# Five edits to an eight-core encoder-layer kernel: warm-up length, order of halo scores and weighted sums, last down product, final norm, store queues

**Profile.** One profiled execution on the slowest core, in us unless ns is written; L12 is line 12 of the kernel. 1 busy time (PEld: TensorE's weight loads), 2 busy tenths in 40 slices (PEclk: granted clock), 3 DMA queues, 4 the chain that ended last, 5 costly groups with the idle time before them and its releaser, 6 DMA issues.

```text
span 453.7 us, 7978 instructions; the slowest of 8 cores (450.2 to 453.7 us)
## 1 busy us (share of the span) xinstructions
PE 439.3 (97%) x3150; PEld 406.1 (89%) x3150; DVE 235.4 (52%) x558; ACT 183.5 (40%) x377; POOL 12.1 (3%) x26
## 2 busy tenths in 40 slices
PE   6999998989999999999999999999999999999993
PEld 5789986879977899988999999999999999999992
DVE  1695714656114460266754766643217565565554
ACT  3883422313332322347344644413255434434444
POOL 1005000000000010000000000000000000000001
PEclk9999999999999999999999999999999999999998
DMA  7983040214101100210310099978999999999401
GB/s 190 332 260 105 1 140 1 94 23 163 48 0 48 46 2 1 92 63 32 125 63 0 12 308 307 342 284 248 255 339 292 281 322 304 318 314 325 163 1 46
DMA packets 21476, 71.34 MB, mean 157 GB/s; under 512 B 2424, under 2 KB 3868, under 8 KB 21440
## 3 DMA queue, kind: packets, MB, share of 16 engines
q1 hardware_dynamic: 21296, 70.58, 48.8%
q10 hardware_dynamic: 144, 0.26, 0.3%
HBM read 70.31 MB, written 0.52 MB: 156 GB/s over the span
## 4 chain that ended last, share of the span: by engine, by line
PE 80%; DVE 2%; ACT 1%; issue 1%; ACTq 0%; DVEq 0%
PE PS L1291 15%; PE PS L1272 11%; PE PS L1316 9%; PE PS L1494 9%; PE PS L1507 9%; PE PS L1528 7%; PE PS L1473 3%; PE PS L1443 3%; PE PS L1358 3%; PE PS L1431 3%; PE PS L1414 2%; PE PS L1389 2%; PE PS L1458 2%; PE PS L1306 2%; PE PS L1405 1%; PE PS L1378 1%
## 5 line engine op out<-in xcount | busy, mean ns | idle before, releaser
L1291 PE MATMUL PS<-WA,HT 128*128 128x256 f32 x768 | 97.3, 286 | 0.0
L1291 PEld LDWEIGHTS PS<-WA,HT 128*128 128x128 f32 x768 | 93.9, 192 | 1.8 <-issue 1.2
L1272 PE MATMUL PS<-HT,WA 128*128 128x512 f32 x288 | 69.5, 394 | 0.0
L1272 PEld LDWEIGHTS PS<-HT,WA 128*128 128x128 f32 x288 | 53.1, 188 | 11.6 <-issue 0.7
L1528 PE MATMUL PS<-WA,GH 128*128 128x512 f32 x132 | 35.6, 407 | 0.0
L864 DVE TENSOR_TENSOR WA<-RA,WA 128x1024 fp32r<-128x1024 f32 x20 | 24.4, 1219 | 17.1 <-ACT WA L651 17.0
L1494 PEld LDWEIGHTS PS<-H,RBW 128*128 128x128 f32 x256 | 31.0, 190 | 1.3
L1494 PE MATMUL PS<-H,RBW 128*128 128x130 f32 x256 | 31.2, 274 | 0.0
L1507 PE MATMUL PS<-H,RBW 128*128 128x128 f32 x256 | 31.2, 275 | 0.0
L651 ACT ACTIVATE WA<-RA 128x1024 fp32r<-128x1024 f32 x20 | 21.1, 1054 | 24.7 <-PE PS L1528 11.5
L1316 PE MATMUL PS<-HQ,RA 128*128 128x130 f32 x256 | 30.7, 275 | 0.0
(11 more groups left out here) (157 smaller groups left out, 655.5 us busy)
## 6 DMA issues: line engine op xcount, KB each, us to landing
RBW<-in_weights SPq DMA_DIRECT2D x72, 512.0 KB, 7.1
RA<-in_weights SPq DMA_DIRECT2D x48, 512.0 KB, 5.4
XT<-in_xt SPq DMA_DIRECT2D x7, 512.0 KB, 12.2
RA<-in_weights SPq DMA_DIRECT2D x4, 256.0 KB, 9.7
XO<-in_xt SPq DMA_DIRECT2D x1, 520.0 KB, 12.6
BT<-in_rel_win SPq DMA_DIRECT2D x1, 512.0 KB
GF<-in_norm_final_g SPq DMA_DIRECT2D x1, 512.0 KB, 8.2
out_y<-ZR SPq DMA_DIRECT2D x2, 256.0 KB, 2.2
```

Of the source, the lines that this page charges most:

```text
L1272: last = pe.matmul(bank(groups[g][4]), w[:, i, k, :], HT[:, j, k, c * 512:(c + 1) * 512], start=k == 0 and i == j, stop=k == KT - 1 and i ...
L1291: last = pe.matmul(PS[:, groups[g][4], x * 256:(x + 1) * 256], HT[:, j, 4 * kh + k, kt * P:(kt + 1) * P], w[:, i, k, :], start=kh == 0 and ...
```

**Old kernel.**

| what | value |
|---|---|
| time of the three runs | 457.15, 471.77, 471.85 us (median 471.77) |
| profiled execution, its own time | 455.46 us |
| its span, slowest core (core 7) | 453.7 us |
| spans of the eight cores | 450.2 to 453.7 us |
| TensorE matmul (PE) busy | 439.3 us, 97% of the span |
| TensorE weight load (PEld) busy | 406.1 us, 89% |
| VectorE (DVE) busy | 235.4 us, 52% |
| ScalarE (ACT) busy | 183.5 us, 40% |
| GpSimd (POOL) busy | 12.1 us, 3% |
| mean granted TensorE clock, core 7 | 0.993 of full speed |

**Reference program.**

```python
h = rms_norm(x, norm_mix_g)
dq, dk, dv, sq, sk, sv, gates = split(h @ w_in)
a = softmax(q1 k1 + bias) - lam * softmax(q2 k2 + bias)          # 4 heads, chunk-causal
y_diff = rms_norm_per_head(a @ dv) * subln_g * (1 - lambda_init)
y_sb = stick_breaking_attention(sq, sk, sv)                       # 8 heads, strictly causal
x = x + (sig(g0) * (y_diff @ w_branch_diff) + sig(g1) * (y_sb @ w_branch_sb)) @ w_out
h = rms_norm(x, norm_ffn_g)
up = h @ w_ffn_up
a = causal_depthwise_conv(up[..., :D_FF], ffn_conv_w, ffn_conv_b)
x = x + (gelu(a) * up[..., D_FF:]) @ w_ffn_down
return x * rsqrt(mean(x * x, -1) + NORM_EPS) * norm_final_g
```

**Modification.** The warm-up issues 18 matmuls on ones in place of 13. In the first pair of heads the halo item's score comes one projection part later, and the steps behind it move with it; in both pairs each av comes two parts after its turn in place of one. The last down product writes the first 512 columns to their end with its third matmul, where the fifth did so. The final norm's mean square of the first half goes, with epsilon, into the bias of the logarithm, and the small addition of the two sums is gone. The two halves of the result are stored from two queues, ScalarE's and SyncE's, in place of one.

```diff
--- before.py
+++ after.py
@@ -108,7 +108,7 @@
 LAST_VALUE = SLOTS.index(("V", "s", 1, 1))
 RAW_A, RAW_B, PAIRS = 4, 12, 3
 SHARED = LAST_VALUE + 1
-WARM_UP = 13
+WARM_UP = 18
 EARLY = 4
 
 SPLIT = [n for n, s in enumerate(SLOTS) if s[0] in ("K", "V", "down")]
@@ -175,6 +175,7 @@
         rinv = sbuf(ctx, "rinv", [P, 2])
         rlam = sbuf(ctx, "rlam", [P, 1])
         ssq = sbuf(ctx, "ssq", [P, 4])
+        rrow = sbuf(ctx, "rrow", [P, 1])
         QF = sbuf(ctx, "QF", [P, 2, Q])
         XO = sbuf(ctx, "XO", [P, KT, Q])
         HQ = sbuf(ctx, "HQ", [P, KT, Q])
@@ -428,8 +429,8 @@
         def diff_pair(u):
             i = 3 * u
             return [[("score", i, 0)], [], [("turn", i)], [("score", i + 1, 0), ("score", i + 1, 1)], [], [],
-                    [("turn", i + 1)], [("av", i + 1)], [("score", i + 2, 0), ("score", i + 2, 1)], [], [],
-                    [("turn", i + 2)], [("av", i + 2)] + ([("zero_q",)] if u else []), [], [], []]
+                    [("turn", i + 1)], [], [("av", i + 1)], [("score", i + 2, 0), ("score", i + 2, 1)], [], [],
+                    [("turn", i + 2)], [], [("av", i + 2)] + ([("zero_q",)] if u else [])]
 
         NT = NPAIR * KT
         tiles = [(p, j) for p in range(NPAIR) for j in reversed(range(KT))]
@@ -454,7 +455,7 @@
         project_to(at["V", "d"][1] + 1)
         steps.append(("bias",))
         project_to(at["K", "d"][2])
-        project_to(at["K", "s"][0], [[]] + diff_pair(0))
+        project_to(at["K", "s"][0], [[], []] + diff_pair(0))
         project_to(at["Q", "s"][0], diff_pair(1))
         project_to(at["K", "s"][2])
 
@@ -612,11 +613,8 @@
                         sp.wait_ge(b_av, NT)
                         sp.dma_start(GF[:, :], t["norm_final_g"].rearrange("(a n) -> a n", a=1)
                                      .to_broadcast((P, D))).then_inc(gf_ld, 16)
-                for c in (1, 0):
-
-                    at = slice(c * 512, (c + 1) * 512)
-                    sp.wait_ge(o_y[c], 1)
-                    sp.dma_start(out[:, at], ZR[:, at]).then_inc(o_st, 16)
+                sp.wait_ge(o_y[0], 1)
+                sp.dma_start(out[:, 0:512], ZR[:, 0:512]).then_inc(o_st, 16)
 
                 sp.wait_ge(o_st, 2 * 16)
 
@@ -826,13 +824,15 @@
                                        accum_out=ssq[:, c:c + 1]).then_inc(o_sq, 1)
                         act.wait_ge(o_sq, c + 1)
                     act.wait_ge(o_su, 1)
-                    act.activation(ssq[:, 3:4], ssq[:, 2:3], ACT.Ln, bias=eps[:, 0:1], scale=1.0 / D).then_inc(o_rt, 1)
+                    act.activation(ssq[:, 3:4], ssq[:, 1:2], ACT.Ln, bias=ssq[:, 2:3], scale=1.0 / D).then_inc(o_rt, 1)
                     act.wait_ge(o_rt, 1)
-                    act.activation(ssq[:, 0:1], ssq[:, 3:4], ACT.Exp, scale=-0.5).then_inc(o_rs, 1)
+                    act.activation(rrow[:, :], ssq[:, 3:4], ACT.Exp, scale=-0.5).then_inc(o_rs, 1)
 
                     act.wait_ge(o_rs, 1)
                     act.wait_ge(o_g, 1)
-                    act.activation(ZR[:, 512:1024], ZG, ACT.Copy, scale=ssq[:, 0:1]).then_inc(o_y[1], 1)
+                    act.activation(ZR[:, 512:1024], ZG, ACT.Copy, scale=rrow[:, 0:1]).then_inc(o_y[1], 1)
+                    act.wait_ge(o_y[1], 1)
+                    act.dma_start(out[:, 512:1024], ZR[:, 512:1024]).then_inc(o_st, 16)
 
                 run = {"ev": ev, "score": score, "turn": turn_, "av": av, "subln": subln, "sb": sb, "scales": scales,
                        "y_last": y_last, "sigmoid": sigmoid, "norm_x": norm_x, "norm2": norm2,
@@ -1146,11 +1146,11 @@
                         at = slice(c * 512, (c + 1) * 512)
                         dve.wait_ge(f_o, c + 1)
                         dve.tensor_tensor(ZR[:, at], bank(4 + c), XR[:, at], ALU.add).then_inc(o_z, 1)
-                    dve.wait_ge(o_sq, 2)
-                    dve.tensor_tensor(ssq[:, 2:3], ssq[:, 0:1], ssq[:, 1:2], ALU.add).then_inc(o_su, 1)
+                    dve.wait_ge(o_sq, 1)
+                    dve.tensor_scalar(ssq[:, 2:3], ssq[:, 0:1], 1.0 / D, EPS, ALU.mult, ALU.add).then_inc(o_su, 1)
 
                     dve.wait_ge(o_rs, 1)
-                    dve.scalar_tensor_tensor(ZR[:, 0:512], ZR[:, 0:512], ssq[:, 0:1], GF[:, 0:512],
+                    dve.scalar_tensor_tensor(ZR[:, 0:512], ZR[:, 0:512], rrow[:, 0:1], GF[:, 0:512],
                                              ALU.mult, ALU.mult).then_inc(o_y[0], 1)
 
                 run = {"ev": ev, "score": score, "turn": turn_, "scales": scales, "bias": bias,
@@ -1521,7 +1521,10 @@
                 def down(n, f):
                     w = pair(n)
                     wait_weights(pe, n)
-                    for c, a, b in ((0, 0, 0), (0, 0, 1), (1, 0, 0), (1, 0, 1), (0, 1, 0), (1, 1, 0)):
+                    order = ((0, 0, 0), (0, 0, 1), (1, 0, 0), (1, 0, 1), (0, 1, 0), (1, 1, 0))
+                    if f == NF - 1:
+                        order = ((0, 0, 0), (0, 0, 1), (0, 1, 0), (1, 0, 0), (1, 0, 1), (1, 1, 0))
+                    for c, a, b in order:
                         if c == b == 0:
 
                             pe.wait_ge((f_h, f_l)[a], f + 1)
```

**Forecast.** TensorE, busy for 97% of the span, was taken to bound the kernel; -2.9 us (attention), 0 to -0.3 (start), -1.2 (norm) and -0.3 (stores) were summed to -4.4, from 457.15 to 452.8 us, stated as 453.0, range 450.5 to 468.5.

**Outcome.** New time over old: 0.9924, so faster.

Over eight executions each, the changed kernel took 451.2 us in the median (450.75 to 469.15) and the kernel before 470.97 us (453.79 to 493.9). That ratio is **0.9924, with a 95% interval of 0.9902 to 0.9945**. On 455.5 us (the middle of nine full-clock times of the kernel before from a later comparison, 453.19 to 458.54) it is 3.5 us, with an interval of 2.5 to 4.5 us. The seven full-clock times of the changed kernel, 450.75 to 451.99 us, have their middle at 451.2 us, which is 4.3 us less and at the edge of that interval.

A forecast was written before the change was run, and what follows sets the result against it.

The forecast's parts named there:

- the sum: Whole kernel: the forecast gains of attention, start and end add up to -4.4 us, about 1%, from 457.15 to 452.8 us.
- The two waits of the first pair: First pair of heads: TensorE's idle 1.57 us ahead of halo score and 1.38 us ahead of weighted sum go, -2.9 us.
- The tight turn of the halo: First pair of heads: a part and query projection, 4.7 us, barely cover the 4.3 us from halo score to probabilities.
- the rival: Tighter halo turn stalls TensorE, the clock halves again behind the gap, and the block stage gives back the rest: 459 us.
- The warm-up: Kernel start: longer warm-up cuts idle ahead of first keys from 3.16 to about 0.9 us; gain 0 to -0.3 us.
- The half clock: Kernel start: the half clock from 10 to 13.5 us may go with the longer warm-up.
- the third slice: First keys: input's third slice ready only at 17.89 us; 70 matmuls of 0.235 us behind it end at 34.3 us.
- The norm: Kernel end: half of the 1.29 us addition goes under the product, the 0.51 us total leaves the chain; -1.2 us.
- The second store queue: Final store: two queues overlap two issues that took 0.82 us together; -0.3 us.

The follow-up runs named there:

- the edits at the kernel's end: Down order, final norm and two store queues changed together against the kernel before; its cores took 449.8 us in the mean (28 cores), 1.2 us less.
- all but the order: The whole change with the attention's old order put back; ratio to the kernel before 0.9954 (0.9917 to 0.9992), full-clock middle 453.7 us.

**Why the prediction was right or wrong.**

**The cause.** The new order of the differential attention is the main cause of the gain. With the kernel before changed in nothing but that order, the cores took 448.5 us in the mean in place of 451.0, and with that order taken back in the whole change they rose from 448.0 to 449.9 us. The rest is the shorter way from the last product to the store, 3.02 us in place of 4.05. The longer warm-up and the second store queue brought nothing that can be measured. The forecast gain was 4.4 us; the ratio of 0.9924 gives 3.5 us (2.5 to 4.5), and the mean core gained 3.1 us.

**The absolute time missed.** The step that failed is the one from the sum to a number: "from 457.15 us to 452.8", stated as 453.0 us. One of three executions was taken as the base, and it was a high one: of nine later times of the kernel before with every core's mean clock at 0.98 or more, seven are lower than it, their middle is 455.5 us, and the profiled execution, 455.46 us by its own time, already said so. Beside the given median of 471.77 us the 453.0 us reads as a gain of 4%, whereas the sum said 1% and the measurement says 0.76%. The range, 450.5 to 468.5 us, was widened for a spread that has nothing to do with the edits, so that 451.2 us lies within it says little for the sum. The step should have been a ratio, 1 - 4.4 / 455.5 = 0.990, kept apart from the spread of the times.

**The two waits of the first pair: right, but read on one core.** The forecast was that both waits of TensorE go, for 2.9 us. Both went. The 2.9 us were read on the slowest core, where the wait ahead of the halo score was 1.57 us; on the eight cores it was 0.57 to 1.57, with a mean of 0.99. The wait ahead of the weighted sum was 1.38 to 1.42 us everywhere; on core 7 the weighted sum began 4.15 us behind the end of its turn's matmuls at 91.43 us. That makes 2.4 us for the mean core, and the stretch from the first keys to the first stick-breaking score became 2.6 us shorter; from the slowest core before to the slowest after it went from 154.45 to 151.18 us, 3.3 us less. Moving the weighted sum alone gave 1.5 us by the cores' mean, the halo score the other 1.0 us.

The wait ahead of the halo score hangs on how late a core's weights land. ScalarE splits a slot of weights (L651) ahead of its work on the queries, and on all eight cores the halo score began 4.58 to 4.59 us behind the start of that split, which itself waited for the transfer. On core 7:

```profile
65.02 1.06 ACT L651 ACTIVATE WA<-RA 128x1024 fp32r<-128x1024 f32 x1 [5.19 <-DMA RA<-in_weights]
```

The slowest core had the longest such wait in five of the six profiled kernels that have it, 1.57 to 2.19 us. So for the slowest core 2.9 us was no bad size, and for the mean core it was 0.5 us too large. How much more than the mean core the slowest one gains stays open, between the 3.5 us of the ratio and the 4.3 us between the middles of nine such times before (455.5 us) and seven after (451.2 us).

**The tight turn of the halo: the rival didn't come, another wait did.** The forecast feared that the halo's turn, 4.7 us behind its score where 4.3 us were needed, would stall. It was 4.5 us behind it, and had no wait on any core. A new wait appeared at the next turn, on one core of eight. Core 6 of the changed kernel, from the next slot's split to that turn:

```profile
81.13 1.06 ACT L649 ACTIVATE WA<-RA 128x1024 fp32r<-128x1024 f32 x1 [4.45 <-DMA RA<-in_weights]
...
82.42 0.29 DVE L939 TENSOR_TENSOR QD<-QF,QD 128x130 fp32r<-128x130 f32 x1 [3.67 <-ACT QD L709]
...
88.85 1.28 DVE L1002 SCALAR_TENSOR_TENSOR PR<-PR,rinv 128x1024 f32<-128x1024 f32 x1
...
90.19 1.09 PE L1378 MATMUL PS<-ident,PR 128*128 128x128 f32 x8 [0.77 <-DVE PR L1002]
```

VectorE had been idle for 3.67 us until the split and ScalarE's query operation behind it were done, and only then came to the scores of this item. On the slowest core the slot was split at the same time, 81.12 us, but its TensorE reached that turn only at 91.36 us, and nothing waited. It cost 0.77 us on a core that was not the slowest. With the new order and nothing else, two of six cores had the same wait, 0.15 and 0.23 us; of 48 profiled cores with the old place of the halo score none had it.

**The warm-up: right that it brings nothing, wrong on the gap.** The idle time ahead of the first keys was to shrink from 3.16 us to about 0.9, at 0.45 us a call. On the core that began as late as that, it was still 2.21 us: 13 calls had taken 5.80 us on the slowest core before and 18 took 6.63 here, so the five more cost 0.83 us, or 0.17 us each. In the mean, 13 calls took 5.30 us on 38 cores and 18 took 6.27 on 24, 0.19 us for each more. The half clock went, as forecast, nearly everywhere: it showed at the first keys of 15 of 40 profiled cores with 13 calls and of one of 24 with 18. That the input's slices set the end of these products held in kind, but not with the slice that was named. The forecast counted 70 matmuls behind the third slice. On the slowest core of the changed kernel the third slice was ready at 16.76 us and nothing waited for it; the last wait was for the second slice's low part, and behind it 82 matmuls ran from 14.56 us to the end at 33.95:

```profile
13.22 1.28 DVE L848 SCALAR_TENSOR_TENSOR HT<-XT,g_mix,HT 128x1024 fp32r<-128x1024 f32 x1 [1.29 <-ACT HT L627]
...
15.47 1.29 DVE L848 SCALAR_TENSOR_TENSOR HT<-XT,g_mix,HT 128x1024 fp32r<-128x1024 f32 x1 [0.96 <-ACT HT L627]
```

With the warm-up alone lengthened, the cores took 451.1 us in place of 451.0, and with it lengthened on top of the edits at the kernel's end 449.9 in place of 449.8.

**The norm: 1.2 us forecast, 1.03 measured.** Half of the last addition, 0.65 us, was to disappear under the last product. It gave 0.46 us, since the first half is done only three matmuls before the end, and the second addition, starting behind the first, begins 0.09 us after the last product. The addition of the two sums, dropped from the chain, gave the other 0.57 us, which is its own 0.51 us and the hand-over.

**The second store queue: 0.3 us forecast, nothing measured.** The two issues of 0.82 us together now run side by side, but the 0.52 MB of the result are moved at 300 to 410 GB/s for 1.7 us, from one queue as from two. With the second queue alone, the end came 3.22 us behind the issue, against 3.16. The Trainium skill, in "DMA: Bandwidth & Descriptors", section "Issuing engines are not separate DMA queues", says that transfers started by different engines run on the same 16 DMA engines and interleave, and that only the time of initiation is saved; the trace agrees, and here even that time brought nothing: with one queue the first bytes moved 0.8 us behind the first issue, when the second issue had just ended, and the rate then had no gap.

**What to carry to other kernels.**

A wait on the engine that bounds the kernel can differ from core to core, here from 0.57 to 1.57 us: read it on all of them before it goes into a sum, and say whether the sum is for the mean core or for the slowest, which here mostly had the longest one. Filling such a wait by reordering pays in full when the next step still has its own distance; count that distance in the durations of the parts in between (4.5 us of matmuls between turn and weighted sum, where 4.15 us had passed before the change). In this kernel 3.4 us at half the clock, in a stretch fed by transfers, cost 0.5 us, so look at what the engine waits for at the full clock before paying for a warmer start. Forecast a ratio rather than a time when the base itself scatters.

**What the runs showed of the hardware that had not been expected.**

**The pace of the warm-up changes midway.** Two windows of core 6 of the changed kernel, in which TensorE did nothing but warm-up matmuls; the count behind PE busy is that of matmul records, and the granted clock is the third number from the end:

```profile
3.00:4.00 1.00, 1.00 (x7) 1.00 (x6) 0.00 (x0) 0.00 (x0) 0.00 (x0) 1.00 0.70 152
5.00:6.00 1.00, 1.00 (x12) 1.00 (x11) 0.05 (x1) 0.85 (x2) 0.00 (x0) 1.00 1.06 346
```

The count per microsecond goes from 7 to 12 within two microseconds, while the granted clock reads 1.00 in both. So a mean per call, taken over a warm-up that changes its pace, doesn't give the price of the next call: 0.45 us by the mean, 0.17 to 0.19 measured. What changes the pace is not shown.

**Key products became slower and value products faster when a tile of 4 bytes a partition was added.** Two groups of key products of the kernel before, core 4, of 24 and 36 matmuls:

```profile
128.71 5.63 PE L1272 MATMUL PS<-HT,WA 128*128 128x512 f32 x24
...
139.43 8.46 PE L1272 MATMUL PS<-HT,WA 128*128 128x512 f32 x36
```

The same two groups with the edits at the kernel's end, core 4:

```profile
127.63 5.76 PE L1272 MATMUL PS<-HT,WA 128*128 128x512 f32 x24
...
138.51 8.66 PE L1272 MATMUL PS<-HT,WA 128*128 128x512 f32 x36
```

The 36 matmuls take 8.66 us in place of 8.46, while 72 value matmuls take 8.78 us in place of 8.89. This holds on all 62 cores read, in all three kernels that have the new column `rrow` (the whole change, the edits at the end, all but the order), and in none of the five that lack it. In the kernel's list of tiles the column stands ahead of the input (HT), the keys and the values, and behind the weights (RA, WA), so it moves the former and not the latter; none of these kernels' other edits at the end touches those products. For 288 key and 768 value matmuls these rates make, as an estimate, 1.6 us more and 1.2 us less. It nearly cancels here: on cores without a wait, the stretch from the first keys to the first stick-breaking score takes 151.19 us with the column (core 4 of the changed kernel) and 151.09 without it (core 4, new order alone). It would also account for the wait ahead of the weighted sum being 1.15 us in place of 1.4 where the old order meets the new column: the 48 key products before it take 0.24 us longer. That the place in memory is the reason is argued from which kernels show it; the column by itself was not tried.
